# Loading a layer's first two expert matrices, instead of its seventh and eighth, into the two extra buffers

**Profiler page.** One profiled execution on the slowest core, in us unless ns is written; L12 is line 12 of the kernel. 1 busy time (PEld: TensorE's weight loads), 2 busy tenths in 40 slices (PEclk: granted clock), 3 DMA queues, 4 the chain that ended last, 5 costly groups with the idle time before them and its releaser, 6 DMA issues.

```text
span 1908.5 us, 21578 instructions
## 1 busy us (share of the span) xinstructions
PE 1565.5 (82%) x8724; PEld 852.4 (45%) x8724; DVE 518.3 (27%) x947; ACT 394.5 (21%) x779; POOL 251.1 (13%) x259
## 2 busy tenths in 40 slices
PE   4999999999999599887777772939969978878773
PEld 2434446566544465443434341427545544444341
DVE  1333457777322400000000004057330000000001
ACT  1211158888300000000000002024100000000000
POOL 2000023434100001010101003010101110101001
PEclk9999999999999599999999996969969999999997
DMA  9387658993524399999999997200669999999994
GB/s 372 136 327 272 265 203 264 319 332 117 199 80 171 150 395 422 421 422 422 421 421 421 421 394 251 83 0 1 235 264 404 419 420 420 421 420 421 420 421 183
DMA packets 157819, 579.69 MB, mean 304 GB/s; under 512 B 13971, under 2 KB 69667, under 8 KB 134977
## 3 DMA queue, kind: packets, MB, share of 16 engines
q1 hardware_dynamic: 136752, 531.22, 69.9%
q0 software_dynamic: 15248, 27.62, 4.3%
q10 hardware_dynamic: 5760, 20.06, 3.2%
HBM read 550.56 MB, written 49.77 MB: 315 GB/s over the span
## 4 chain that ended last, share of the span: by engine, by line
PE 46%; DMA 37%; DVE 6%; issue 6%; ACT 3%; POOL 1%; SPq 0%; ACTq 0%; POOLq 0%; DVEq 0%
DMA mem<-in_moe_w_down_dram 31%; PE bank L528 9%; PE bank L1586 8%; PE bank L1573 7%; PE bank L878 6%; PE bank L823 3%; DMA mem<-in_moe_w_gate_dram 3%; PE bank L327 2%; PE bank L846 2%; DMA mem<-in_mod_w_dram 2%; PE bank L1900 1%; PE bank L1870 1%; ACT mem L917 1%; PE bank L1851 1%; PE bank L1859 1%
## 5 line engine op out<-in xcount | busy, mean ns | idle before, releaser
L1573 PE MATMUL bank<-mem 128*64 128x256 f32 x4160 | 477.0, 384 | 87.0 <-DMA mem<-in_moe_w_up_dram 39.2
L1573 PEld LDWEIGHTS bank<-mem 128*64 128x64 f32 x4160 | 305.2, 138 | 260.4 <-DMA mem<-in_moe_w_up_dram 60.6
L1586 PE MATMUL bank<-mem 128*64 128x512 f32 x1040 | 252.4, 630 | 89.3 <-DMA mem<-in_moe_w_down_dram 80.2
L1726 DVE COPY mem<-bank 128x256 f32<-128x256 f32 x65 | 27.6, 425 | 702.4 <-PE bank L1580 702.4
L1528 POOL DMA_INDIRECT ys_dram<-mem x65 | 64.8, 997 | 860.7 <-ACT mem L1677 479.3
L1586 PEld LDWEIGHTS bank<-mem 128*64 128x64 f32 x1040 | 75.6, 143 | 224.2 <-issue 132.3
L528 PE MATMUL bank<-mem 128*128 128x512 f32 x384 | 172.4, 602 | 1.4 <-DMA mem<-in_ssd_w_in_dram 1.4
L1677 ACT ACTIVATE mem<-bank 128x512 f32<-128x512 f32 x65 | 38.8, 597 | 609.8 <-PE bank L1586 609.8
L528 PEld LDWEIGHTS bank<-mem 128*128 128x128 f32 x384 | 71.7, 192 | 99.2 <-issue 96.9
L823 PE MATMUL bank<-mem 128*128 128x512 f32 x256 | 115.2, 593 | 0.0
L878 PE MATMUL bank<-mem 128*128 128x512 f32 x256 | 111.0, 594 | 1.8 <-issue 0.9
(11 more groups left out here) (258 smaller groups left out, 1436.2 us busy)
## 6 DMA issues: line engine op xcount, KB each, us to landing
mem<-in_moe_w_up_dram SPq DMA_DIRECT2D x65, 2048.0 KB, 27.3
mem<-in_moe_w_down_dram SPq DMA_DIRECT2D x65, 2048.0 KB, 26.9
mem<-in_moe_w_gate_dram SPq DMA_DIRECT2D x65, 2048.0 KB, 26.4
mem<-in_mod_w_dram SPq DMA_DIRECT2D x24, 2048.0 KB, 8.8
ys_dram<-consts SPq DMA_DIRECT2D x54, 512.0 KB, 7.8
mem<-in_ssd_w_in_dram SPq DMA_DIRECT2D x10, 2048.0 KB, 9.2
mem<-ac_dram ACTq DMA_DIRECT2D x32, 512.0 KB, 5.6
mem<-in_ssd_w_out_dram SPq DMA_DIRECT2D x4, 2048.0 KB, 11.7
```

The source lines that it names most:

```text
L1573: mm = nc.tensor.matmul(bank[half * BR:(half + 1) * BR, 0:HF], lhsT=x[:, k], rhs=w[:, k, half * HF:(half + 1) * HF], start=(k == 0), stop= ...
L1586: mm = nc.tensor.matmul(bank[half * BR:(half + 1) * BR, :], lhsT=ht[:, k % 2, k // 2 * BR:(k // 2 + 1) * BR], rhs=w[:, k, half * COLS:(hal ...
```

**Timings so far.**

- time, median of 3 runs: 1910.04 us (1909.84 to 1910.54)
- profiled execution: its time, its span: 1910.54 us, 1908.5 us
- TensorE busy (PE): 1565.5 us, 82% of the span
- DMA, mean over the span: 304 GB/s
- chain that ended last: PE 46%, DMA 37%, DVE 6%, issue 6%
- of it, loads of the down matrices: 31%
- loads of gate, up and down matrices: 65 each, 2048.0 KB, median 26.4 to 27.3 us from issue to landing

**Reference program.**

```python
xb = h[buf_tok].reshape(n_blocks, MOE_ROW_BLOCK, d)

def run_block(args):
    xblk, e = args
    return (jax.nn.silu(xblk @ w_gate[e]) * (xblk @ w_up[e])) @ w_down[e]

yb = lax.map(run_block, (xb, block_e)).reshape(cap, d)
return jax.ops.segment_sum(yb * buf_w[:, None].astype(yb.dtype), buf_tok, num_segments=t)
```

**Change tried.** In both layers slots 6 and 7 hold units 0 and 1 (gate 0 and up 0) and no longer units 6 and 7 (up 2 and down 1). They are still the first to be issued, on the same condition, so loads are now issued in the order of use. Units 2 to 7 take the six ring slots that units 0 to 5 took, under the same waits. Unit 8 then goes to the slot that unit 2 left, and waits for unit 2 to be used, where it went to the slot of unit 0. In the same way units 9 to 13 follow units 3 to 7, where they followed units 1 to 5. From unit 14 on each unit follows the unit six before it, in both kernels. In the second layer the loop of issues starts at unit 11 with seven rounds, where it started at unit 14 with six rounds and a tail of separately written issues.

```diff
@@ -166,9 +166,9 @@
             if n < first6:
                 return 5 if n == first6 - 1 else order3[(n - U_Z) % 3]
             for u in U_MOE:
-                if n in (u + 6, u + 7):
-                    return n - u
-            return order6[(n - first6 - 2 * sum(n > u + 7 for u in U_MOE)) % 6]
+                if n in (u, u + 1):
+                    return 6 + n - u
+            return order6[(n - first6 - 2 * sum(n > u for u in U_MOE)) % 6]
 
         use_of, seen, last_of, holder = [], [0] * 8, [], [None] * 8
         for n in range(N_UNITS):
@@ -259,9 +259,9 @@
         def load_unit(sp, n):
             if n == first6 - 1:
                 sp.wait_ge(z_mm, NT * GROUPS)
-            elif n in (U_MOE[0] + 6, U_MOE[0] + 7):
+            elif n in (U_MOE[0], U_MOE[0] + 1):
                 sp.wait_ge(gn_tp, 16)
-            elif n in (U_MOE[1] + 6, U_MOE[1] + 7):
+            elif n in (U_MOE[1], U_MOE[1] + 1):
                 sp.wait_ge(wo_mm, 1)
             elif last_of[n] is not None:
                 sp.wait_ge(*used(last_of[n]))
@@ -1468,18 +1468,19 @@
 
         def moe_sp(sp, l):
             n0 = U_MOE[l]
-            at = n0 + 14
+            at = n0 + 2 + 3 * PRE[l]
             last = n0 + 3 * NB[l]
-            for n in (n0 + 6, n0 + 7, *range(n0, n0 + 6), *range(n0 + 8, at)):
+            static = 3 * BODIES if NB[l] > E else 0
+            for n in range(n0, at):
                 load_unit(sp, n)
-            with sp.Fori(0, LOOP - 1) as i:
+            with sp.Fori(0, LOOP - static // (3 * BODIES)) as i:
                 for u in range(3 * BODIES):
                     which, e = moe_unit(at + u - n0, l)
                     used_sem, v = used(at + u - 6)
                     sp.wait_ge(used_sem, i * BODIES + v)
                     sp.dma_start(unit(at + u, k=(KD, KD, KF)[which]), expert_source(l, which, i * BODIES + e)
                                  ).then_inc(ring_in[slot_of(at + u)], 16)
-            for n in range(at + 3 * BODIES * (LOOP - 1), last):
+            for n in range(last - 1 - static, last):
                 which, e = moe_unit(n - n0, l)
                 if e < E:
                     load_unit(sp, n)
```

**Predicted.** The prediction took DMA loads to bound both expert stages. A restart 6.6 us later less a closed gap of 2.0 us loses 4.6 us a layer, 9.2 us in both: 1910.0 becomes 1919.2 us, range 1914.5 to 1923.5 us.

**Outcome.** New time over old: 1.0051, so slower.

| | before | after |
|---|---|---|
| time, median of 5 runs each | 1910.27 us (1909.84 to 1912.66) | 1920.63 us (1918.73 to 1921.05) |
| ratio, 95% interval | | 1.0051 (1.0041 to 1.0062) |
| span of the profiled execution | 1908.5 us | 1917.9 us |
| first expert matmul to the last expert's weights landed, layer 1 | 486.1 us | 491.7 us |
| the same, layer 2 | 465.4 us | 470.5 us |

What follows compares the result with a forecast made beforehand.

Steps and rivals of the forecast that it cites:

- The stages are bound by the loads, so idle DMA time is lost for good: Both expert stages: the DMA runs on a plateau of about 421 GB/s, 4.98 us per 2.097 MB unit.
- All eight prefilled units are there before the experts begin, so their order gains nothing: Before the experts: the DMA moves 1 GB/s at 640 to 650 us, so issuing gate 0 earlier starts nothing earlier.
- The DMA restarts 6.6 us later: Start of each expert stage: unit 8 is released by gate 1 at 674.1 us, where gate 0 released it at 667.5.
- A gap of 2.0 us closes: Ahead of unit 14 in each layer: the DMA idled until its issue at 699.4 us; the change closes this gap.
- 4.6 us a layer, 9.2 us in all: Both expert stages: net loss, the restart's 6.6 us less the closed gap's 2.0 us in each layer.
- The other side: Early expert blocks: matmuls set the pace and absorb the later restart, only closed gaps count, 1906 us; chance of faster 0.04.

**Why the prediction was right.**

The main cause: two of the eight weight buffers serve the ring only once in a layer, and whichever units (loads of 2 MB, one matrix each) stand in them free no buffer for a following load when they are used. With the first expert's gate and up matrices (gate 0, up 0) there, the first matmuls free nothing, and the loads, which the expert stages are bound by, restart at the use of gate 1 and not of gate 0. The restart came 13.1 us after the first expert matmul in place of 6.0 us in the first layer, 12.7 in place of 5.7 us in the second, and the stages grew by 5.6 and 5.1 us. With that later restart alone, and buffers, order of loads and loop as before, the kernel took 1920.38 us against 1911.69 us for the kernel before in the same runs, a ratio of 1.0048; the whole change made 1.0051.

Point by point:

- *The stages are bound by the loads, so idle DMA time is lost for good.* Right. The plateau is 420 to 422 GB/s in both kernels. When the restart was put off further, to the use of the first expert's down matrix, it came 8.5 and 8.4 us later than with a wait for gate 1, and the stages grew by 8.0 and 8.3 us more. The Trainium skill, "DMA: Bandwidth & Descriptors", section "Where 436 GB/s comes from", puts the ceiling of the SBUF ports at 435 GB/s. The plateau here is 97% of that, so by the Trainium skill's figure some 3% at most are left with which to catch up, an estimate. The same section has loads from HBM bound at about 358 GB/s for a core, its half of what two cores share; this trace, with one core at work, shows 421 GB/s, and the measurement decides.
- *All eight prefilled units are there before the experts begin, so their order gains nothing.* Right. In the first layer the DMA moves 1 GB/s at 640 to 650 us in both kernels, and the first expert matmul began at 662.0 us, not earlier than the 661.2 us of before. In the second layer it came 2.0 us earlier, counted from the end of the first stage; but it did so too where only the restart was put off and the order of the loads stayed (266.8 us in both, 268.9 us before).
- *The DMA restarts 6.6 us later.* The step is right and its size short: the restart was issued 7.1 and 7.0 us later, counted from the first matmul, and the DMA lost 7.3 and 7.2 us by it. The figure was taken from the end of a merged row of two issues to the start of another; start against start it is 674.09 - 667.18 = 6.9 us. The gap was counted from the same end and would be 2.4 us from the start, so this slip drops out of the sum: 6.9 - 2.4 is again about 4.5 us. The further 0.3 to 0.4 us was not traced.
- *A gap of 2.0 us closes, ahead of the load that is unit 14, counted from 0.* Right in mechanism and size. In the 20 us around it the rate went from 383 to 424 GB/s and in the second layer from 380 to 425 GB/s, which gave back 1.9 and 2.1 us. With the restart as before and the gap made smaller, by holding units 8 and 9 (gate 3 and up 3) in the extra buffers, the stages became 1.3 and 0.8 us shorter, at a ratio of 0.9983 (0.9974 to 0.9992).
- *4.6 us a layer, 9.2 us in all.* Somewhat too small, by the term of the restart: 7.3 - 1.9 = 5.4 us and 7.2 - 2.1 = 5.1 us, where the stages grew by 5.6 and 5.1 us. In the first layer 0.4 us more was lost in the last 20 us of the stage (303 in place of 312 GB/s). Both stages add up to 10.7 us. The two profiled spans differ by only 9.4 us, as the stretch between the stages was 2.0 us shorter, for a reason that was not traced, and the start 0.9 us later; the medians differ by 10.4 us. 1919.2 us was told, 1920.63 us measured.
- *The other side: the early blocks run at the pace of the matmuls, and the later restart is absorbed there.* This would have made the kernel faster, 1906 us, and it didn't come about, though the first half of it is true. Up to 751 us the loads from unit 14 on were issued in step with the matmuls, 1.0 us later than before, and nothing of the loss was to be seen in them. But the stock of weights ran out earlier: the first load in the chain of waits landed at 773.3 us in place of 798.7 us, and from 778 us on the loads were issued mostly 6 to 7 us later than before. The loss was deferred and not absorbed.

That the restart is only one case of a more general sum is shown by holding units 4 and 5 (down 0 and gate 2) in the extra buffers: the restart stays at the use of gate 0, but a gap of 4.0 us opens some 20 us later, and the kernel is 0.36% slower (0.22 to 0.50%). The same counting of buffers gave only 1913.7 us for it, and 1918.76 us was measured: it foresaw the gap and neither the dip behind it nor the slower end of the stage.

**What to carry to other kernels.**

A buffer that serves only once should hold a unit that is used late, not the first one. In this kernel the ratio to the kernel before went from 1.0051 (units 0 and 1 there) over 1.0036 (4 and 5) and 1 (6 and 7, the kernel before) to 0.9983 (8 and 9). Every use of a ring buffer is what releases the next load, and a stage bound by loads pays for each microsecond in which it has no free buffer. For such a change, list which use releases which load, add up the DMA's idle time until both kernels issue in step again, and don't look for the loss where it arises: while there is a stock of weights the matmuls hide it, and here it came out some 80 to 100 us later, at the first wait for weights. Loading things in the order of use gains nothing once all of them have landed before the first use.

**What was not expected.**

- After a gap in which the load queue had run dry, with units 4 and 5 in the extra buffers, a second dip followed: 290 GB/s at 698 to 702 us, 1.2 us lost, with loads issued 3.6 to 4.6 us apart. In that kernel the DMA also lost 1.1 us more than before in the last 20 us of each stage (289 for 312 and 231 for 254 GB/s). Neither cause was isolated.
- The full rate comes clearly behind the issue of a restart. With the change the issue stands at 675.09 us; from 672 to 676 us the rate is 4 GB/s and from 676 to 680 us 340 GB/s, which at 421 GB/s is 3.2 us of transfer. So it is as if the full rate had begun at 676.8 us, 1.7 us after the issue, an estimate from these rows. (In windows of a quarter of a microsecond the rate is 0 from 675 to 676 us, 524 GB/s just behind it and still 393 GB/s just ahead of 678 us.) Before, with the issue at 667.18 us and 315 GB/s from 668 to 672 us, the same estimate is 1.8 us, so it all but cancels in the difference.
